# Mixing normed tokens by attention probabilities: one product 128 features wide, or two column tiles of 64

## The diff under test

Each product of `mix` becomes two, with 64 features of weights each. The first writes partitions 0 to 63 of the bank, in one half of the array's columns, the second partitions 64 to 127, in the other half. `half(b)` is `slice(64 * b, 64 * b + 64)`, and `DH` is 64. The columns that are streamed, the banks, the waits and the copy stay as they are.

```diff
                 n = 2 * (heads.stop - heads.start) * NQ
                 for a in (0, 1):
                     r = 2 * rp + a
-                    last = nc.tensor.matmul(ps[:, YBANK + i % 2, a * n:a * n + n], htok[:, r, k * P:k * P + P],
-                                            PT[:, r, :, heads, :].rearrange("p g h n -> p g (h n)"), start=True, stop=True)
+                    for b in (0, 1):
+                        w = slice(k * P + b * DH, k * P + b * DH + DH)
+                        last = nc.tensor.matmul(ps[half(b), YBANK + i % 2, a * n:a * n + n], htok[:, r, w],
+                                                PT[:, r, :, heads, :].rearrange("p g h n -> p g (h n)"), start=True,
+                                                stop=True)
                 last.then_inc(y_done, 1)
```

## The computation

```python
s = jnp.einsum('nbqhd,nbkhd->nbhqk', qb, kb) * (Dh ** -0.5)
p = jnp.exp(where(mask, s, NEG_INF) - m)
o = jnp.einsum('nbhqk,nbkhd->nbqhd', p, vb) / l      # vb = values, h @ w_v
outs.append(o)
...
o = jnp.einsum('gbsh,gbshd->bshd', softmax(lses), jnp.stack(outs))
return o.reshape(B, S, D_MODEL) @ w_o
```

## Where the time went without the edit

| what | value |
|---|---|
| time, median of 3 runs | 623.15 us (622.42 to 623.82) |
| profiled execution | 624.16 us, span of its slowest core 622.4 us |
| TensorE (PE) busy | 539.6 us, 87% of the span |
| VectorE (DVE), ScalarE (ACT) busy | 411.7 us, 233.8 us |
| mixing products, line 1170, 320 records | 50.4 us busy, mean 311 ns; 8% of the chain that ended last |
| value products, line 1186, 512 records | 32.0 us busy, mean 296 ns; 5% of the chain |
| copies out of the mixing, line 682, 80 records | 27.3 us busy, mean 341 ns |

### Its profile

The page is one execution under the profiler, slowest core; times in us unless marked ns, Lnnn a source line. Parts: engine busy times, 40 slices in busy tenths (PEclk is TensorE's granted clock), DMA queues, the critical chain, the costliest instruction groups (busy, mean ns, idle before and its releaser), DMA issues.

```text
span 622.4 us, 10184 instructions; the slowest of 8 cores (614.4 to 622.4 us)
## 1 busy us (share of the span) xinstructions
PE 539.6 (87%) x4192; PEld 451.6 (73%) x4192; DVE 411.7 (66%) x650; ACT 233.8 (38%) x381; POOL 0.2 (0%) x4
## 2 busy tenths in 40 slices
PE   2329999999979999899997988999999999699763
PEld 1129988878868888787986988999856997466310
DVE  0896799987857887598931157889896895322103
ACT  3252140423023220421225366666794751333201
POOL 0000000000000000000000000000000000000000
PEclk9855899999988999799998688999999899799998
DMA  8999999998879976999797065999999999999991
GB/s 220 343 331 326 331 325 269 329 315 276 271 236 331 333 251 231 314 325 325 242 320 290 1 236 193 329 317 345 338 345 337 332 331 344 338 339 342 327 361 69
DMA packets 33479, 182.97 MB, mean 294 GB/s; under 512 B 4184, under 2 KB 4440, under 8 KB 17818
## 3 DMA queue, kind: packets, MB, share of 16 engines
q1 hardware_dynamic: 33434, 182.33, 88.3%
HBM read 182.05 MB, written 0.26 MB: 293 GB/s over the span
## 4 chain that ended last, share of the span: by engine, by line
PE 69%; DVE 12%; DMA 10%; ACT 5%; issue 2%; SPq 1%; DVEq 0%; ACTq 0%
PE ps L1198 12%; PE ps L1200 12%; PE ps L1199 12%; PE ps L1170 8%; PE ps L1295 8%; DMA ada_ring<-adaw 5%; PE ps L1186 5%; DMA w_raw<-wstream 5%; PE ps L1220 5%; PE ps L1238 3%; DVE ada_ring L859 2%; DVE w_lo L851 2%; ACT w_hi L621 2%; DVE w_raw L859 2%; PE ps L1158 1%
## 5 line engine op out<-in xcount | busy, mean ns | idle before, releaser
L859 DVE CUSTOM_DVE_ANT_0 ada_ring<-ada_ring,cond,ada_bias 128x1024 f32<-128x1024 f32 x88 | 109.9, 1282 | 39.5 <-DMA ada_ring<-adaw 38.9
L851 DVE TENSOR_TENSOR w_lo<-w_raw,w_hi 128x2048 fp32r<-128x2048 f32 x30 | 68.6, 2290 | 44.5 <-ACT w_hi L621 44.3
L1220 PE MATMUL ps<-h_near,w_raw 128*128 128x68 f32 x384 | 57.2, 318 | 21.2 <-DMA w_raw<-wstream 16.4
L1220 PEld LDWEIGHTS ps<-h_near,w_raw 128*128 128x128 f32 x384 | 55.0, 231 | 25.7 <-issue 19.8
L621 ACT CAST w_hi<-w_raw 128x2048 fp32r<-128x2048 f32 x30 | 57.1, 1906 | 14.4 <-DMA w_raw<-wstream 13.5
L1198 PE MATMUL ps<-w_hi,act_parts 128*66 128x256 f32 x184 | 53.3, 290 | 4.5 <-DVE act_parts L944 2.6
L1199 PE MATMUL ps<-w_hi,act_parts 128*66 128x256 f32 x184 | 52.8, 287 | 0.0
L1170 PE MATMUL ps<-probs_t,h_by_token 128*128 128x136 f32 (+1 forms) x320 | 50.4, 311 | 2.5 <-ACT probs_t_near L665 0.7
L1198 PE MATMUL ps<-h_hi,w_hi 128*128 128x512 f32 x128 | 51.5, 402 | 0.5 <-DVE rope_b L914 0.5
L1170 PEld LDWEIGHTS ps<-probs_t,h_by_token 128*128 128x128 f32 x320 | 46.0, 218 | 7.3 <-issue 5.3
L682 ACT COPY mixed<-ps 128x272 f32<-128x272 f32 (+1 forms) x80 | 27.3, 341 | 63.2 <-PE ps L1170 61.5
(11 more groups left out here) (144 smaller groups left out, 959.5 us busy)
## 6 DMA issues: line engine op xcount, KB each, us to landing
w_raw<-wstream SPq DMA_DIRECT2D x77, 1024.0 KB, 11.1
w_raw_more<-wstream SPq DMA_DIRECT2D x45, 1024.0 KB, 14.2
ada_ring<-adaw SPq DMA_DIRECT2D x88, 512.0 KB, 9.2
w_raw<-adaw SPq DMA_DIRECT2D x8, 512.0 KB, 18.5
x_all<-xT SPq DMA_DIRECT2D x4, 512.0 KB, 10.1
cond<-cb SPq DMA_DIRECT2D x1, 512.0 KB, 3.8
x_own<-xown SPq DMA_DIRECT2D x1, 264.0 KB
cos<-rope SPq DMA_DIRECT2D x1, 256.0 KB
```

The lines of the kernel that those rows point to most:

```text
L851: nc.vector.tensor_tensor(lo(n, ALL), raw(n, ALL), hi(n, ALL).bitcast(F32), ALU.subtract).then_inc(lo_ready, 1)
L859: nc.vector.tensor_tensor_reduce(ada(c), ada(c), cond[:, :], 1.0, bias[:, m:m + 1], ALU.mult, ALU.add, modv[:, m:m + 1]).then_inc(mod_read ...
L1220: last = nc.tensor.matmul(ps[:, bank, i * TQ:i * TQ + TQ], raw(n, w), hwin[:, k, OWNED], start=(k == 0), stop=(k == KT - 1))
```

## Forecast, written ahead of the run

It took the ScalarE copy loop to bound mixing at full clock and TensorE the last stretch at half clock; 3.3 to 4.1 us saved against 2.6 lost, net about -1.2, gave 621.9 us, 619.0 to 624.2 eight times in ten.

## On the chip

Faster: a run takes 0.72% less time than it did.

The changed kernel takes 618.71 us (median of 4 runs, 618.09 to 619.03); the kernel before, on the same chip, 623.15 us. The ratio is 0.9928 (95% interval 0.9908 to 0.9947): faster by 0.7%, about 4.4 us. One run of the kernel before (633.5 us) and, further down, one of those beside the experiments (650.37) and one of the last experiment (664.22) fell into a second, slower state of the chip; medians and ratios leave them out. The profiled execution took 618.65 us, with a span of 616.9 us (before 624.16 and 622.4).

A forecast was written before the change was run, and what follows sets the result against it.

The forecast's parts named there:

- The slow stretch: Last mixing stretch, clock 0.50: overlapping halves make the copy loop the limit; 8 pairs of steps save 3.3 to 4.1 us.
- Its pace for a pair: Slow stretch: two overlapping halves cost 0.127 us against 0.218 for a whole product, taken from the value products' 0.063 each.
- The rise of the clock: Last mixing stretch: the granted clock should rise within it, as under the value products; no size given.
- the sum: Slow stretch saves 3.3 to 4.1 us, full-clock waits add 2.6: net about -1.2 us, 621.9 us predicted.
- The full-clock term: Mixing at full clock: each turn of the copy loop grows about 0.1 us; some 26 waits that count, +2.6 us.
- The feared way to slower: Full-clock halves, 136 columns, at 0.08 us: turns grow 0.2 us or more, 625.5 us; slower by over 0.2% given 0.18.

The follow-up runs named there:

- the last experiment: Kernel before with whole products everywhere, plus eight products never read in TensorE's waits around the last mixing stretch; 618.98 us, ratio 0.9902.

## Review

### Why the prediction had the direction right and the size wrong

The kernel was forecast at 621.9 us and took 618.7, just below the lower bound of 619.0. The main cause of the gain: ahead of the last mixing stretch TensorE waits over 3 us, its granted clock falls from 1.00 to 0.50 (1.2 GHz), and before the change all 64 records of the stretch, 13.93 us, ran at 0.50. At that clock a whole product's record starts every 0.213 us, and a pair of halves side by side every 0.113; and under halves the clock rose again within the stretch. The stretch, to the value products behind it, falls from 14.28 to 8.71 us in the mean of the cores. With whole products and the clock kept at 1.00 by eight products whose result nobody reads, it took 9.08 us and the kernel was 1.0% faster than before (ratio 0.9902), so the half clock was the cost. With both halves sent to the same half of the array, a step at half clock took 0.90 us, against 0.59 side by side and 0.85 whole, so it is the overlap of the two halves that makes them cheap there, not their shorter weight loads.

Point by point:

- **The slow stretch, forecast to save 3.3 to 4.1 us, saved 5.6.** The mechanism was right: the copy loop becomes the limit, at 1.17 us for two steps while the clock is at 0.50 (forecast 1.2 to 1.3). Its pace for a pair, 0.127 us, came from the value products and was near the 0.113 measured; that is partly luck, since the value products keep their pace at either clock and these halves don't. The rise of the clock was named but not put into the sum: about six steps ran at 0.59 us and ten at 0.46, against 0.85 before. 6 x 0.26 + 10 x 0.39 gives 5.5 us. Overlap at half clock alone would give 16 x 0.26 = 4.2 us; the rise of the clock adds the rest.
- **The full-clock term, forecast as a loss of 2.6 us, wasn't a loss. This is the step that failed.** It set the eight records of a step at equal intervals of 0.063 us, the average of the value products, so that the last would start 0.44 us after the first, against 0.35 with whole products, and each turn of the copy loop would grow by about 0.1 us. The halves start in pairs instead. With 136 columns a pair follows the last after 0.116 us, just as a whole product's record does, and the turn stayed as it was, 1.25 us against 1.26. With 68 columns pairs are 0.059 us apart and whole products 0.112; the turn fell from 1.08 to 0.91 us, and the way from the last quarter's first mixing product to its last stretch became 1.4 us shorter. The value products, a pair every 0.119 us at half clock and at full, were no measure for this.
- **A loss that the sum didn't have.** Each burst of halves in the first three quarters costs 0.3 us at its edges: from the last whole product ahead to the first behind, 3.91 us against 3.60, since weight loads no longer start under the product before them: the first sits behind an idle of 0.35 us. The kernel before has the same loss wherever its value products follow whole-array products (0.07 us of overlap and not 0.16), so it comes with the change of tile shape. Three bursts make the first quarter 0.88 us longer (26.68 against 25.80). The Trainium skill, page "TensorEngine Tiling (Array Packing)", section "Key Properties", says that a change of tiling mode drains TensorE; the idle 0.35 us ahead of the first weight load agrees. At the start of the last quarter's mixing 1.2 us were lost in the mean of the cores. Halves in those quarters alone made the kernel 0.6% slower (ratio 1.0064).
- **The sum.** 5.6 and 1.4 gained, 1.2 lost: 5.8 us, where 1.2 were forecast. Another 1.0 us was gained behind the value products (269.78 against 270.76) and isn't explained. So the span fell by 6.7 us in the mean of the cores, 618.66 to 611.96. The slowest core, which sets the time, gained less: the profiled spans differ by 5.5 us, the medians by 4.4, and the cores of one run lie further apart than before, 605.1 to 616.9 us against 614.4 to 622.4. What spreads them stays open.
- **The feared way to slower, halves of 136 columns at 0.08 us a record and turns of the loop 0.2 us longer, didn't come**: a pair took 0.116 us, 0.058 a record, and the turns didn't grow. Halves did lose in those quarters, at the edges of the bursts.

Halves in the last quarter alone would avoid the early loss. They took 618.49 us (ratio 0.9904, 0.9881 to 0.9927) with the first quarter back at 25.81 us, but their interval overlaps that of the whole change (0.9908 to 0.9947). On four cores TensorE stopped for 0.4 to 1.0 us within a burst, most likely for its own instructions, and the end behind the value products took 271.27 us and not 269.78, which isn't explained. Halves in the first three quarters alone cost 4.0 us; 1.7 are seen at the start of the last quarter's mixing and 2.1 at the end, in the mean of the cores, and why the slowest core lost more stays open as well.

### What to carry to other kernels

Look at the granted clock of a stretch before costing its products: behind a wait of 3.25 us the same products took 13.93 us and not 8.71, and keeping TensorE busy through the wait was here worth as much as reshaping the products. The two together weren't tried. Two column tiles side by side paid with 68 columns, where a pair took about half the time of a whole product, and not with 136, where it took as long. Each burst of them between whole-array products cost 0.3 us here, so they belong in long stretches and not in many short bursts. The pace of a product with the same weight shape elsewhere in the kernel isn't a price: look at the starts of its single records and at the clock, take bounds from it, and don't add it up as a loss.

### What was not expected of the hardware

- Under whole products with 68 columns, TensorE showed as busy for 13.93 us and the clock stayed at 0.50; under halves in the same place, side by side or both in the same half of the array, it rose to 1.00 within the stretch. Why it rose there and not before isn't shown.
- Whole products with 68 columns started hardly closer together than those with 136, 0.112 against 0.116 us at full clock; with half the features and 68 columns it was 0.059. So there the features of the weights set the distance, and not the columns.
- The value products, 64 records of 68 columns, took 4.05 us while the clock averaged 0.71 and 4.00 us in the kernel with the clock at 1.00: their pace hardly depends on the clock. Halves in the mixing stage start twice as close at full clock, though they have the same shape. What limits the value products wasn't tried.
- Halves in the same half of the array took 0.113 us a record at half clock (0.90 us for eight), whole products 0.213 (0.85 us for four) with the same 68 columns.
